# Hybrid decoder layer: up products of the MLP over both activation parts at once, their two sums added on VectorE

**Profile.** One profiled execution on the slowest core, in us unless ns is written; L12 is line 12 of the kernel. 1 busy time (PEld: TensorE's weight loads), 2 busy tenths in 40 slices (PEclk: granted clock), 3 DMA queues, 4 the chain that ended last, 5 costly groups with the idle time before them and its releaser, 6 DMA issues.

```text
span 344.5 us, 6239 instructions
## 1 busy us (share of the span) xinstructions
PE 331.7 (96%) x2436; PEld 290.6 (84%) x2436; DVE 249.8 (73%) x480; ACT 180.5 (52%) x269; POOL 78.8 (23%) x121
## 2 busy tenths in 40 slices
PE   7879899999999999999999999999999999999995
PEld 6547788878655689999989898989898969898983
DVE  1664649998987557579887786969696775858556
ACT  4543753425537785559656636363636354454520
POOL 7492098659790500300000000000000001000000
PEclk9989999999999999999999999999999999999999
DMA  7999979999998933406555557585748556300003
GB/s 274 426 421 415 421 283 296 317 377 344 340 414 324 398 134 92 156 0 228 183 202 205 194 206 287 182 314 184 311 185 311 189 190 216 144 2 0 3 0 122
DMA packets 15293, 80.04 MB, mean 232 GB/s; under 512 B 1686, under 2 KB 3102, under 8 KB 8096
## 3 DMA queue, kind: packets, MB, share of 16 engines
q1 hardware_dynamic: 14864, 78.97, 61.2%
q0 software_dynamic: 256, 0.54, 0.7%
q10 hardware_dynamic: 144, 0.13, 0.1%
HBM read 78.57 MB, written 1.06 MB: 231 GB/s over the span
## 4 chain that ended last, share of the span: by engine, by line
PE 88%; DVE 4%; issue 2%; POOL 2%; ACT 2%; POOLq 0%; ACTq 0%; DVEq 0%
PE bank L1123 26%; PE bank L1124 24%; PE bank L1125 24%; PE bank L1146 3%; PE bank L1185 2%; PE bank L1373 1%; PE bank L1392 1%; PE bank L1381 1%; PE bank L1547 1%; PE bank L1199 1%; DVE w_lo L750 1%; PE bank L1543 1%; POOL prob L362 1%; PE bank L1294 1%; PE bank L1544 1%
## 5 line engine op out<-in xcount | busy, mean ns | idle before, releaser
L1123 PE MATMUL bank<-act_hi,w_hi 128*128 128x256 f32 x528 | 152.1, 288 | 3.1 <-ACT act_hi L501 1.1
L1124 PE MATMUL bank<-act_lo,w_hi 128*128 128x256 f32 x528 | 149.6, 283 | 0.0
L1125 PE MATMUL bank<-act_hi,w_lo 128*128 128x256 f32 x528 | 149.5, 283 | 0.0
L1123 PEld LDWEIGHTS bank<-act_hi,w_hi 128*128 128x128 f32 x528 | 101.3, 192 | 11.4 <-issue 8.6
L1124 PEld LDWEIGHTS bank<-act_lo,w_hi 128*128 128x128 f32 x528 | 101.4, 192 | 0.4
L1125 PEld LDWEIGHTS bank<-act_hi,w_lo 128*128 128x128 f32 x528 | 101.4, 192 | 0.0
L730 DVE TENSOR_TENSOR w_lo<-raw,w_hi 128x2048 fp32r<-128x2048 f32 x34 | 77.9, 2291 | 22.8 <-ACT w_hi L461 22.8
L461 ACT ACTIVATE w_hi<-raw 128x2048 fp32r<-128x2048 f32 x42 | 80.1, 1908 | 18.6 <-DMA raw<-in_stream 12.6
L401 POOL TENSOR_TENSOR w_lo<-raw,w_hi 128x512 fp32r<-128x512 f32 (+1 forms) x48 | 51.3, 1105 | 35.6 <-ACT w_hi L461 11.7
L850 DVE SCALAR_TENSOR_TENSOR bank<-glu,cols,bank 128x227 f32<-128x227 f32 (+28 forms) x116 | 44.1, 466 | 3.7 <-ACT bank L532 3.7
L690 ACT ACTIVATE bias<-bank,cols 128x256 f32<-128x256 f32 x44 | 22.3, 557 | 30.4 <-PE bank L1125 30.4
(11 more groups left out here) (195 smaller groups left out, 348.1 us busy)
## 6 DMA issues: line engine op xcount, KB each, us to landing
raw<-in_stream SPq DMA_DIRECT2D x55, 1024.0 KB, 6.9
raw<-in_stream SPq DMA_DIRECT2D x32, 512.0 KB, 7.1
xt<-in_x_t SPq DMA_DIRECT2D x2, 512.0 KB, 4.5
bias<-toeplitz_rows SPq DMA_DIRECT2D x1, 1024.0 KB, 11.2
xt<-in_x_t SPq DMA_DIRECT2D x1, 1024.0 KB, 8.5
out<-xmod SPq DMA_DIRECT2D x3, 256.0 KB, 2.0
gate<-gate_rows POOLq DMA_DIRECT2D x2, 256.0 KB, 6.6
gates_b<-in_ada_b_gates SPq DMA_DIRECT2D x1, 256.0 KB, 8.9
```

The lines of the kernel that those rows point to most:

```text
L1123: nc.tensor.matmul(o, sh, mh, start=first, stop=False)
L1124: nc.tensor.matmul(o, sh, ml, start=False, stop=False)
L1125: return nc.tensor.matmul(o, sl, mh, start=False, stop=last)
```

**Timings so far.**

| what | value |
|---|---|
| median of 3 runs | 346.2 us (345.23 to 349.02) |
| time of the profiled execution | 346.32 us |
| its span in the profile | 344.5 us |
| TensorE matmul (PE) busy | 331.7 us, 96% |
| TensorE weight load (PEld) busy | 290.6 us, 84% |
| VectorE (DVE) busy | 249.8 us, 73% |
| ScalarE (ACT) busy | 180.5 us, 52% |
| GpSimd (POOL) busy | 78.8 us, 23% |
| chain that ended last | PE 88%, DVE 4%, issue 2%, POOL 2%, ACT 2% |

**Reference program.**

```python
def causal_dwconv(x, w, b):
    K, C = w.shape
    y = lax.conv_general_dilated(
        x, w[:, None, :], window_strides=(1,), padding=[(K - 1, 0)],
        dimension_numbers=("NWC", "WIO", "NWC"), feature_group_count=C)
    return y + b

        ...
        xn2 = rmsnorm(x, norm2_g[l]) * (1.0 + sc2) + sh2
        h = causal_dwconv(xn2 @ w_up[l], ffn_dw_w[l], ffn_dw_b[l])
        u, g = jnp.split(h, 2, axis=-1)
        x = x + g2 * ((jax.nn.silu(g) * u) @ w_down[l])
```

**Modification.** High and low activations lie side by side in one tensor, so one matmul of 512 columns with the high weight makes the high sum in the left half of a bank and the low-activation sum in the right half; a matmul of 256 columns with the low weight adds to the left half. For up slots 1 to 21 ScalarE copies the left half to SBUF, VectorE adds the right half to it, and the taps read this sum instead of PSUM. The gate product and the split of its result move to the pass over the next slot, on both engines. Slot 0 keeps its matmuls of 256 columns.

```diff
@@ -136,8 +136,8 @@
         w_lo = sb("w_lo", [P, PARTS, SLOT], f32r)
         xt = sb("xt", [P, KT, SEQ])
         xmod = sb("xmod", [P, KT, SEQ])
-        act_hi = sb("act_hi", [P, KT, SEQ], f32r)
-        act_lo = sb("act_lo", [P, KT, SEQ], f32r)
+        act = sb("act", [P, 2 * KT, SEQ], f32r)
+        act_hi, act_lo = act[:, 0::2, :], act[:, 1::2, :]
         xr = sb("xr", [P, ST, D_MODEL])
         gate = sb("gate", [P, 2, D_MODEL])
         cols = sb("cols", [P, N_COLS])
@@ -191,6 +191,7 @@
         ug = bias[:, 0:4, :].rearrange("p (t g) s -> p t g s", t=2)
         silu_g = bias[:, 4:6, :]
         hid = bias[:, 6:8, :]
+        up_sum = glu[:, :, 0:SEQ].rearrange("p (t g) s -> p t g s", t=2)
         out_rows = xmod[:, :, :].rearrange("p (i a) b -> p i (a b)", i=2 * ST)
         hid_hi = sb("hid_hi", [P, 4, SEQ], f32r)
         hid_lo = sb("hid_lo", [P, 4, SEQ], f32r)
...
@@ -281,6 +282,10 @@
 
             b, half = OUT_AT[n]
             return bank[b][:, half * SEQ:half * SEQ + SEQ]
+
+        def up_of(t, g):
+
+            return up_sum[:, t % 2, g, :] if t >= 1 else bank[UP_BANK[0][g]][:, 0:SEQ]
 
         block = ctx.enter_context(nc.Block())
 
@@ -681,13 +686,24 @@
             for i in range(2 * ST):
                 nc.scalar.activation(xr[:, i // 2, (i % 2) * 512:(i % 2) * 512 + 512], bank[i][:, :], ACT.Copy).then_inc(x2_rows, 1)
 
+            def up_copy(t):
+
+                act.wait_ge(w_used, SP_AT["up", t] + 1)
+                if t >= 3:
+                    act.wait_ge(tap0, 2 * (t - 1))
+                for g in range(2):
+                    nc.scalar.activation(up_sum[:, t % 2, g, :], bank[UP_BANK[t % 2][g]][:, 0:SEQ], ACT.Copy).then_inc(up_copied, 1)
+
             def tap_two(t):
 
-                act.wait_ge(w_used, SP_AT["up", t] + 1)
+                if t == 0:
+                    act.wait_ge(w_used, SP_AT["up", t] + 1)
+                else:
+                    act.wait_ge(summed, 2 * t)
                 if t >= 2:
                     act.wait_ge(hidden, t - 1)
                 for g in range(2):
-                    nc.scalar.activation(ug[:, t % 2, g, :], bank[UP_BANK[t % 2][g]][:, 0:SEQ], ACT.Identity,
+                    nc.scalar.activation(ug[:, t % 2, g, :], up_of(t, g), ACT.Identity,
                                          scale=col("ffn_w", (g * FT + t) * FFN_TAPS + 2),
                                          bias=col("ffn_b", g * FT + t)).then_inc(tap2, 1)
 
@@ -703,16 +719,21 @@
                     act.wait_ge(w_used, SP_AT["down", t // 2 - 2] + 1)
                 nc.scalar.activation(hid_hi[:, t % 4, :], hid[:, t % 2, :], ACT.Copy).then_inc(hid_hi_ready, 1)
 
+            waiting = []
             m0 = SP_AT["up", 0]
             for m in range(m0, len(SPLIT)):
                 done = m > m0 and SPLIT[m - 1][0] == "up"
-                if done:
-                    tap_two(SPLIT[m - 1][1])
+                if done and SPLIT[m - 1][1] > 0:
+                    up_copy(SPLIT[m - 1][1])
                 if m > m0:
                     split_hi(m + 2)
                 if done:
+                    tap_two(SPLIT[m - 1][1])
+                if waiting:
+                    hid_high(waiting.pop())
+                if done:
                     gate_silu(SPLIT[m - 1][1])
-                    hid_high(SPLIT[m - 1][1])
+                    waiting.append(SPLIT[m - 1][1])
 
             act.wait_ge(out_ready, 2 * ST)
             act.dma_start(out[ST - 1, :, 768:], out_rows[:, 2 * ST - 1, 256:]).then_inc(stored, 16)
@@ -1052,16 +1073,23 @@
             nc.vector.tensor_tensor(w_lo[:, m % PARTS, cut], slot("up", 1)[:, cut], w_hi[:, m % PARTS, cut].bitcast(f32),
                                     ALU.subtract).then_inc(lo_done, 1)
 
+            def sum_up(t):
+
+                for g in range(2):
+                    dve.wait_ge(up_copied, 2 * (t - 1) + g + 1)
+                    nc.vector.tensor_tensor(up_sum[:, t % 2, g, :], up_sum[:, t % 2, g, :],
+                                            bank[UP_BANK[t % 2][g]][:, SEQ:2 * SEQ], ALU.add).then_inc(summed, 1)
+
             def earlier_taps(t):
 
                 for g in range(2):
                     dve.wait_ge(tap2, 2 * t + g + 1)
-                    nc.vector.scalar_tensor_tensor(ug[:, t % 2, g, 1:], bank[UP_BANK[t % 2][g]][:, 0:SEQ - 1],
+                    nc.vector.scalar_tensor_tensor(ug[:, t % 2, g, 1:], up_of(t, g)[:, 0:SEQ - 1],
                                                    col("ffn_w", (g * FT + t) * FFN_TAPS + 1), ug[:, t % 2, g, 1:],
                                                    ALU.mult, ALU.add).then_inc(tap1, 1)
                 for g in range(2):
                     dve.wait_ge(tap1, 2 * t + g + 1)
-                    nc.vector.scalar_tensor_tensor(ug[:, t % 2, g, 2:], bank[UP_BANK[t % 2][g]][:, 0:SEQ - 2],
+                    nc.vector.scalar_tensor_tensor(ug[:, t % 2, g, 2:], up_of(t, g)[:, 0:SEQ - 2],
                                                    col("ffn_w", (g * FT + t) * FFN_TAPS), ug[:, t % 2, g, 2:],
                                                    ALU.mult, ALU.add).then_inc(tap0, 1)
 
@@ -1081,19 +1109,27 @@
                 nc.vector.tensor_tensor(hid_lo[:, t % 4, :], hid[:, t % 2, :], hid_hi[:, t % 4, :].bitcast(f32),
                                         ALU.subtract).then_inc(hid_lo_ready, 1)
 
+            waiting = []
             m0 = SP_AT["up", 0]
             for m in range(m0, len(SPLIT)):
                 done = m > m0 and SPLIT[m - 1][0] == "up"
-                if done:
-                    earlier_taps(SPLIT[m - 1][1])
+                if done and SPLIT[m - 1][1] == 0:
+                    earlier_taps(0)
+                elif done:
+                    sum_up(SPLIT[m - 1][1])
                 if m > m0 and SPLIT[m - 1] == ("down", G2_SUM_AT):
                     g2_rows_out()
+                if waiting:
+                    gate_hidden(waiting[0])
                 split_lo(m + 2)
+                if done and SPLIT[m - 1][1] > 0:
+                    earlier_taps(SPLIT[m - 1][1])
+                if waiting:
+                    hid_low(waiting.pop())
                 if m > m0 and SPLIT[m - 1][0] == "down" and 1 <= SPLIT[m - 1][1] <= KT // 2:
                     g2_products(SPLIT[m - 1][1] - 1)
                 if done:
-                    gate_hidden(SPLIT[m - 1][1])
-                    hid_low(SPLIT[m - 1][1])
+                    waiting.append(SPLIT[m - 1][1])
 
             dve.wait_ge(gate2_ready, 32)
             dve.wait_ge(x2_rows, 2 * ST)
@@ -1547,6 +1583,12 @@
                         last = nc.tensor.matmul(bank[UP_BANK[0][g]][:, 0:SEQ], wh, xl, start=False, stop=(k == KT - 1))
                 last.then_inc(w_used, 1)
 
+            def wide_product(o, k, wide, first, last):
+
+                wh, wl = wide
+                nc.tensor.matmul(o[:, :], wh, act[:, 2 * k:2 * k + 2, :], start=first, stop=False)
+                return nc.tensor.matmul(o[:, 0:SEQ], wl, act_hi[:, k, :], start=False, stop=last)
+
             def up_second():
 
                 m = SP_AT["up", 1]
@@ -1557,27 +1599,28 @@
                     for k in range(KT):
                         if g == 0 and k == SHARED_K:
                             ready(m)
-                        last = product(bank[UP_BANK[1][g]][:, 0:SEQ], weights(m, k * 2 * P + g * P, P),
-                                       acts(k, 0, SEQ), k == 0, k == KT - 1)
+                        last = wide_product(bank[UP_BANK[1][g]], k, weights(m, k * 2 * P + g * P, P), k == 0, k == KT - 1)
                 last.then_inc(w_used, 1)
 
             def up(t):
 
                 m = SP_AT["up", t]
                 ready(m)
-                pe.wait_ge(tap0, 2 * (t - 1))
+                if t == 2:
+                    pe.wait_ge(tap0, 2)
+                else:
+                    pe.wait_ge(summed, 2 * (t - 2))
                 if t == 2 * G2_SUM_AT + 4:
                     pe.wait_ge(g2_rows, 1)
                 for g in range(2):
                     for k in range(KT):
-                        last = product(bank[UP_BANK[t % 2][g]][:, 0:SEQ], weights(m, k * 2 * P + g * P, P),
-                                       acts(k, 0, SEQ), k == 0, k == KT - 1)
+                        last = wide_product(bank[UP_BANK[t % 2][g]], k, weights(m, k * 2 * P + g * P, P), k == 0, k == KT - 1)
                 last.then_inc(w_used, 1)
 
             def g2_sum():
 
                 pe.wait_ge(g2_step, KT)
-                pe.wait_ge(tap0, 2 * (2 * G2_SUM_AT + 3))
+                pe.wait_ge(summed, 2 * (2 * G2_SUM_AT + 2))
                 for q in range(2):
                     last = nc.tensor.matmul(bank[UP_BANK[0][0]][64 + 32 * q:96 + 32 * q, :], ones[:, 0:32],
                                             g2_part[:, 512 * q:512 * q + 512], start=True, stop=True)
```

(4 more changed lines are left out.)

**Estimate beforehand.** TensorE was taken as the bound where the change acts; 346.2 - 2.4 (wide matmuls) + 5 (TensorE stalls) + 2 (the end) = 350.8 us, slower, with a range of 344.5 to 356 us.

**Effect.** Change in run time: +3.6%.

The changed kernel takes 359.54 us in the median (358.98 to 360.18, 4 runs) against 347.0 us before in the same runs: the ratio is 1.036, 95% interval 1.032 to 1.041, so it is slower. Its profiled execution took 360.03 us, with a span of 357.3 us against 344.5.

The account below looks back on a forecast made before the run.

Parts of the forecast that it names:

- TensorE was the bound and would save little: Where the change acts, TensorE's matmuls follow without a gap; each wide matmul saves 7 ns, 2.4 us over 21 up slots.
- the new order ties the engines in a ring: ScalarE and VectorE steps wait for one another across slots, so a group takes some 16.7 us, just under TensorE's 16.9.
- four groups would run late: Four groups with the two gate products (2.60 us) take 19.3 us each and together lose some 9 us.
- the ring of weight parts: It has about 4 us in hand at its tightest slot, so TensorE stalls for about 5 us.
- The end: Last down slot waits for the last up slot's products, whose chain is longer by copy and sum: about 2 us more.
- The way to the other side: ScalarE and VectorE overlap more, the ring's slack covers four groups and the end, only TensorE's saving is left: 344 us.

**Why the prediction was right in direction and too small in size.**

The measured outcome, 12.5 us slower, has one main cause, a ring of waits that makes VectorE late. In the new order ScalarE and VectorE wait for each other in a ring: SiLU, copies, high split, low split, taps, next SiLU, 6.71 us for a pass over an up slot. A group of two up slots and a down slot takes 18.59 us where VectorE also makes the second gate's products, and TensorE needs 16.89. With the SiLU moved one pass later and the gate product put behind the low split, so that the ring is open and all work still there, the kernel took 348.43 us instead of 359.54. That shows the cause. What this kernel still loses lies at the start, which has a cause of its own (below).

The forecast was 4.6 us slower. It had the ring right and the path by which the ring's lateness reaches TensorE wrong, and it put two terms at nothing, the start (3.7 us) and the clock (2.4 us).

- **That TensorE was the bound and would save little** was right. Predicted 2.4 us; a group got 0.2 us shorter, which is about 2 us over the ten pairs and the single slot. The wide matmul removes no column, only one start in three.
- **That the new order ties the engines in a ring, and that four groups would run late,** was right. Its length was set too high: 16.7 and 19.3 us were forecast for a group, 16.07 and 18.59 were measured, mostly since two copies take 0.64 us where a pair of taps with scale and bias (1.02 us) stood for them, and two sums 0.75 instead of 0.87. Four groups lose 4 x 1.7 = 6.8 us, not 9.
- **That about 5 us of this would reach TensorE, at the ring of weight parts,** is the step that failed. This ring is the three buffers for split weights. Its slack, put at about 4 us without a row that shows it, nearly sufficed against 6.8 us of lateness: TensorE waited 0.4 us for low weight parts. The lateness was paid where TensorE waits for VectorE directly: 1.3 us ahead of the gate sum, and at the exchange of the second gate, where VectorE adds the bias to the rows before TensorE may reuse the bank. That addition began 9.7 us after its down slot had begun instead of 5.6, and TensorE stood 4.7 us. That these 6.0 us lie near the 5 forecast is luck: the forecast reckoned them for another wait. The stretch from down slot 5 to up slot 17 lost 8.4 us. With only this addition moved one pass earlier, the ring still closed, the kernel took 352.23 us, with neither that stall nor the slow clock behind it.
- **The clock** had no term. TensorE stood for 4.7 us, and in the next 6.24 us its granted clock was 0.52, with pairs of matmuls 0.64 us apart for 0.35, which is the 1.2 GHz level instead of 2.4; in the 7.71 us behind them it was 1.00. The two up slots cost 2.36 us more. The Trainium skill, "TensorE: Matmul & The Clock Gate", section "Part 1: The HAM clock gate", under "What's actually happening", says that "the default state is throttled, and activity releases the throttle"; the trace agrees, with the two clocks just given.
- **The start** had no term either. Down slot 0 needs the gate product of up slot 1, and one pass later was too late by 2.80 us; another 1.00 us went to the taps of up slot 0, which now stand behind a high split. With the order changed alone, without copies and sums, the part from up slot 0 to the end took 2.6 us more, nearly all of it there; with copies and sums alone, in the old order, this start lost nothing (23.37 us against 23.66).
- **The end** was forecast at 2 us and measured at 1.4.

So the sum should have read: start 3.7, the stretches with the stalls at the gate sum and the exchange 6.1, clock 2.4, end 1.4, and a saving of 0.9 in the stretches without a stall, 12.7 us in the profile, rather than -2.4 + 5 + 2; in the other stretches the saving is contained in the losses. The way to the other side, that the engines overlap enough and only the saving stays, failed: even with the ring open the kernel was 0.7% slower than before, since it still lost 2.8 us ahead of down slot 0.

The order of the lists matters: ScalarE waited 2.65 us for the SiLU's input while its next high split could have run, as it did when the SiLU was moved behind it. The Trainium skill, "TensorE: Matmul & The Clock Gate", section "Architectural detail: the array is 16× 32×32, not 1× 128×128", says "ACT/DVE are strict FIFO"; the trace agrees with that, by these 2.65 us.

The two parts were also tried apart: the order alone 351.13 us, copies and sums in the old order 377.69, both together 359.54. Copies and sums are what is dear, the new order makes them cheaper, and it leaves one wait too many. Not tried: an order that also brings the first gate product forward.

**What to carry to other kernels.**

When work moves off a bound engine, follow the waits of the helpers around one full pass and compare that length with the bound engine's period; the busy shares (73% and 54% here) don't show it. A helper that runs late costs nothing until some wait reads its lateness directly, so list every wait of the bound engine on that helper, one-time exchanges and the first and last pass included, and not only the ring of buffers. A stall on TensorE should be priced with the slow stretch that can follow it; here one of 4.7 us was followed by a stretch that cost 2.36 us.

**What the runs showed of the hardware.**

One matmul of 512 columns starts 233 ns before the next and one of 256 columns 120 ns, both at full granted clock, so twice the width saves 7 ns of 240. The taps take the same time from SBUF as from PSUM: 479 and 478 ns in the changed kernel against 481 and 473 before. In the changed kernel, between up slot 0 and the end of the last up slot, the granted clock fell only after the stall of 4.7 us; after the stall of 2.80 us ahead of down slot 0 the next slots kept their full pace (5.67 and 11.30 us). The length of the stall alone doesn't decide, though: with copies and sums in the old order a stall of 1.85 us was followed by 2.72 us at a granted clock of 0.69.
